# Row normalisation moved to the landing order, the output projection's second half begun with resident weight blocks, and stores issued ahead of fetches

### What is the reference?

```python
hx = _rmsnorm(x, norm_mix) * (1.0 + sc_m) + sh_m          # 2048 latent rows; the same for 256 context rows
p_x, q_x, k_x, v_x = _split_proj(hx @ w_in)
attn_x = _attend(q_x, k_all, v_all)
pool_x = _pool_mixer(p_x, pool_w, pool_scale)
mix_x = jnp.concatenate([pool_x, attn_x], axis=-1) @ w_out # output projection, 2048 x 2048
x = x + g_m * mix_x
hf = _rmsnorm(x, norm_ffn) * (1.0 + sc_f) + sh_f
x = x + g_f * ((silu(hf @ w_gate) * (hf @ w_up)) @ w_down)
return _rmsnorm(x, final_norm)
```

### What does the change do?

In the prologue each x_rows of tiles 8 to 17 moves to an earlier or later place among the copies of ScalarE and VectorE: tiles 8 to 11 between the first keep_u, 12 to 15 around keep_turned(2), 16 and 17 from the start of the second block to t = 14 of the first. In the output projection the order of the column blocks of hv = 0 becomes 3, 2, 0, 1; the weights of blocks 3 and 2 are the ones that hv = 1 left in SBUF, so 4 of 16 wo loads go, and wo rotates through four rooms where it had three. Sync issues the stores of tiles 0 to 3, two fetches, the stores of tiles 4 to 7, then six fetches; before, one fetch followed each store. Waits that named block 0 or 3 of hv = 0 now name the first or last block of the order (not all shown).

```diff
@@ -590,28 +590,32 @@
             for k in range(4, 8):
                 x_rows(k)
             keep_turned(1, range(8))
-            for t in range(0, FIRST_TILES, 2):
-                keep_u(0, t, t)
-            for k in range(8, 12):
-                x_rows(k)
+            x_rows(8)
+            x_rows(9)
+            keep_u(0, 0, 0)
+            x_rows(10)
+            keep_u(0, 2, 2)
+            x_rows(11)
+            keep_u(0, 4, 4)
+            keep_u(0, 6, 6)
+            x_rows(12)
             for t in range(FIRST_TILES, 16):
                 if t % 2 == 0:
                     keep_u(0, t, t % 4)
                 if t == 7:
                     keep_turned(2, range(8))
-                if t in (8, 9):
-                    x_rows(2 * t - 4)
-                    x_rows(2 * t - 3)
+                    x_rows(13)
+                    x_rows(14)
+                if t == 8:
+                    x_rows(15)
                 if t in (10, 11):
                     keep_turned(3, range(4 * (t - 10), 4 * (t - 10) + 4))
+                if t == 14:
+                    x_rows(16)
+                    x_rows(17)
             for t in range(16):
                 if t % 2 == 0:
-                    if t == 0:
-                        act.wait_ge(*row_ready.at(15))
                     keep_u(1, t, t % 4)
-                if t == 0:
-                    x_rows(16)
-                    x_rows(17)
                 if 1 <= t < 5:
                     keep_turned(4, (2 * t - 2, 2 * t - 1))
 
...
@@ -735,8 +739,13 @@
                 scale_win(0, c)
                 if c == 0:
                     keep_turned(1, range(8))
-            for t in range(1, FIRST_TILES, 2):
-                keep_u(0, t, t)
+            x_rows(8)
+            keep_u(0, 1, 1)
+            x_rows(9)
+            keep_u(0, 3, 3)
+            x_rows(10)
+            keep_u(0, 5, 5)
+            x_rows(11)
             dve.wait_ge(*gqk_in[0].at(0))
             dve.tensor_scalar(out=gqk[:, 0, :], in0=gqk[:, 0, :], scalar1=1.0 / math.sqrt(128.0), scalar2=None, op0=ALU.mult).then_inc(*gq_scaled.mark(0))
             for a in range(2):
...
@@ -1016,6 +1025,8 @@
         PAIR0 = (0, 6, 12, 18)
         H = 6
         DOWN_ORDER = (1, 2, 5, 6, 7, 3, 4)
+        OUT_ORDER = {1: (0, 1, 2, 3), 0: (3, 2, 0, 1)}
+        LAST = {hv: OUT_ORDER[hv][3] for hv in (1, 0)}
 
         def units_of(p, g):
 
...
@@ -1042,11 +1053,19 @@
             load(what)
             free.append((room_of[what], what))
 
-        for hv in (1, 0):
-            for n in range(4):
-                for kh in range(2):
-                    load_and_leave(("wo", hv, n, kh))
-        free.appendleft((4, ("gate row",)))
+        free.append((4, ("gate row",)))
+        for n in range(4):
+            for kh in range(2):
+                load(("wo", 1, n, kh))
+                if n < 2:
+                    free.append((room_of["wo", 1, n, kh], ("wo", 1, n, kh)))
+        for n in (3, 2):
+            for kh in range(2):
+                room_of["wo", 0, n, kh] = room_of["wo", 1, n, kh]
+                free.append((room_of["wo", 0, n, kh], ("wo", 0, n, kh)))
+        for n in (0, 1):
+            for kh in range(2):
+                load_and_leave(("wo", 0, n, kh))
         free.append((3, ("out done",)))
         for p in range(2):
             for g in range(4):
...
@@ -1148,7 +1167,8 @@
 
         def tensor_ffn(pe):
             def weights(*what):
-                pe.wait_ge(*w_in[room_of[what]].at(what))
+                landed = ("wo", 1) + what[2:] if what[0] == "wo" and what[2] in (2, 3) else what
+                pe.wait_ge(*w_in[room_of[what]].at(landed))
                 return room(*what)
 
             def out_part(hv, n, kh, slot, t):
...
@@ -1161,10 +1181,10 @@
                         pe.wait_ge(*o_scaled.at((31, t - 4)))
                     if t == 7:
                         pe.wait_ge(*o_kept.at(31))
-                elif kh == 0 and (hv, n) == (0, 0):
+                elif kh == 0 and (hv, n) == (0, OUT_ORDER[0][0]):
                     pe.wait_ge(*ffn_kept[t % 2].at((1, t // 4, 4 + t % 4)))
                 elif kh == 0:
-                    pe.wait_ge(*out_read.at((hv, n - 1, t)))
+                    pe.wait_ge(*out_read.at((hv, OUT_ORDER[hv][OUT_ORDER[hv].index(n) - 1], t)))
                 for kc in range(8):
                     m_ = pe.matmul(bank(t), lhsT=cat(kh * 8 + kc, c, c + 128), rhs=slot[:, kc, :], start=(kh == 0 and kc == 0), stop=(kh == 1 and kc == 7))
                 if kh == 1:
...
@@ -1339,27 +1359,28 @@
                         out_part(1, n, kh, slot, t)
             for hv in (1, 0):
                 if hv == 0:
-                    first = [weights("wo", 0, 0, kh) for kh in range(2)]
+                    n0 = OUT_ORDER[0][0]
+                    first = [weights("wo", 0, n0, kh) for kh in range(2)]
                     for kh in range(2):
                         for t in range(4):
-                            out_part(0, 0, kh, first[kh], t)
+                            out_part(0, n0, kh, first[kh], t)
                     turn(1, 1, range(8))
                     for kh in range(2):
                         for t in range(4, 8):
-                            out_part(0, 0, kh, first[kh], t)
-                    for n in (1, 2):
+                            out_part(0, n0, kh, first[kh], t)
+                    for n in OUT_ORDER[0][1:3]:
                         for kh in range(2):
                             slot = weights("wo", 0, n, kh)
                             for t in range(8):
                                 out_part(0, n, kh, slot, t)
-                halves = [weights("wo", hv, 3, kh) for kh in range(2)]
+                halves = [weights("wo", hv, LAST[hv], kh) for kh in range(2)]
                 for kh in range(2):
                     for t in range(4):
-                        out_part(hv, 3, kh, halves[kh], t)
+                        out_part(hv, LAST[hv], kh, halves[kh], t)
                 for t in range(4, 8):
-                    out_part(hv, 3, 0, halves[0], t)
+                    out_part(hv, LAST[hv], 0, halves[0], t)
                 for t in range(4, 8):
-                    out_part(hv, 3, 1, halves[1], t)
+                    out_part(hv, LAST[hv], 1, halves[1], t)
                     if t == 6:
                         turn(hv, 0, (0, 1, 2))
                 turn(hv, 0, (3, 4, 5, 6, 7))
...
@@ -1980,17 +2001,16 @@
                 fetch(1, t)
             for t in range(8):
                 keep_early(t)
-            for t in range(8):
-                keep(1, t, 1536)
-                if t >= 1:
-                    sp.wait_ge(*norm_rows[(t - 1) % 2].at((1, t - 1)))
-                    sp.wait_ge(*x1_early[(t - 1) % 4].at(t - 1))
-                    sp.wait_ge(*x1_out[(t - 1) % 4].at((1, t - 1)))
-                    fetch(0, t - 1)
-            sp.wait_ge(*norm_rows[1].at((1, 7)))
-            sp.wait_ge(*x1_early[3].at(7))
-            sp.wait_ge(*x1_out[3].at((1, 7)))
-            fetch(0, 7)
+            for step in (0, 1, 2, 3, "x0", "x1", 4, 5, 6, 7, "x2", "x3", "x4", "x5", "x6", "x7"):
+                if step in range(8):
+                    keep(1, step, 1536)
+                else:
+                    t = int(step[1])
+                    sp.wait_ge(*norm_rows[t % 2].at((1, t)))
+                    sp.wait_ge(*x1_early[t % 4].at(t))
+                    sp.wait_ge(*x1_out[t % 4].at((1, t)))
+                    fetch(0, t)
+            sp.wait_ge(*x1_in[1].at(("x", 0, 7)))
             sp.wait_ge(*ffn_kept[0].at((1, 1, 6)))
             sp.wait_ge(*ffn_kept[1].at((1, 1, 7)))
             for i, part in enumerate((CP, QT)):
```

More of the change, by code:

```diff
@@ L1081, in room_free @@
             elif kind == "out done":
-                eng.wait_ge(*resid_added.at(("o", 0, 3, 7)))
+                eng.wait_ge(*resid_added.at(("o", 0, LAST[0], 7)))
             elif kind == "wo":
@@ L1181, in turn @@
                         pe.wait_ge(*norm_rows[1].at((hv, 4 * s_ + 3)))
-                    pe.wait_ge(*(out_read.at((hv, 3, b)) if jp < nb else ffn_kept[jp % 2].at((hv, s_, jp - nb))))
+                    pe.wait_ge(*(out_read.at((hv, LAST[hv], b)) if jp < nb else ffn_kept[jp % 2].at((hv, s_, jp - nb))))
                     for half in range(2):
@@ L1203, in plain @@
                     elif w == 2:
-                        pe.wait_ge(*out_read.at((0, 3, b)))
+                        pe.wait_ge(*out_read.at((0, LAST[0], b)))
                     else:
@@ L1452, in copies @@
                 elif i == 0:
-                    act.wait_ge(*resid_added.at(("d", 0, 3, 3, TILES[7]) if p else ("o", 0, 3, 7)))
+                    act.wait_ge(*resid_added.at(("d", 0, 3, 3, TILES[7]) if p else ("o", 0, LAST[0], 7)))
                 if i > 0:
@@ L1507, in scalar_ffn @@
             for hv in (1, 0):
-                for n in range(3):
+                for n in OUT_ORDER[hv][0:3]:
                     for t in range(8):
```

(20 more changed lines are left out.)

### What does the profiler show before the change?

How to read it: one execution, slowest core, us unless ns; L and a number is a source line. 1 busy time by engine, 2 the same in 40 slices (tenths; PEclk the granted TensorE clock), 3 DMA queues, 4 the chain that set the end, 5 groups by cost and what they waited for, 6 DMA issues and landing times.

```text
span 2634.4 us, 41238 instructions; the slowest of 8 cores (2621.0 to 2634.4 us)
## 1 busy us (share of the span) xinstructions
PE 2502.2 (95%) x14292; PEld 1237.6 (47%) x14292; DVE 1700.2 (65%) x2522; ACT 903.3 (34%) x1559; POOL 170.0 (6%) x318
## 2 busy tenths in 40 slices
PE   2789998999999899999999999999999999999996
PEld 2444445666644444444444444444444444444443
DVE  2236577888434356565668658777766658667778
ACT  4232568898823333222211220223221220221123
POOL 1001220000100000000000000000000000000100
PEclk7799999999999999999999999999999999999998
DMA  9894115887647976446526534995827434643993
GB/s 225 201 179 88 33 32 163 274 286 260 191 112 182 260 163 147 73 72 112 92 49 121 92 65 79 190 212 133 182 49 124 89 65 82 111 84 61 167 183 131
DMA packets 54423, 356.46 MB, mean 135 GB/s; under 512 B 6304, under 2 KB 6608, under 8 KB 19664
## 3 DMA queue, kind: packets, MB, share of 16 engines
q0 software_dynamic: 30768, 222.50, 46.0%
q1 hardware_dynamic: 23456, 131.33, 14.5%
HBM read 499.70 MB, written 37.77 MB: 204 GB/s over the span
## 4 chain that ended last, share of the span: by engine, by line
PE 84%; DVE 6%; DMA 4%; issue 4%; ACT 2%; DVEq 0%; POOL 0%; another core or an unknown queue 0%; SPq 0%; ACTq 0%; POOLq 0%
PE ps L1247 22%; PE ps L1252 17%; PE ps L1327 15%; PE ps L361 10%; PE ps L1169 6%; PE ps L1332 4%; PE ps L490 3%; PE ps L471 3%; PE ps L1214 2%; DVE arena L868 2%; DMA x1keep<-arena 1%; DMA arena<-x 1%; DMA arena<-win 1%; ACT arena L570 1%; DVE arena L1800 1%
## 5 line engine op out<-in xcount | busy, mean ns | idle before, releaser
L1247 PE MATMUL ps<-arena 128*128 128x512 bf16 x2688 | 594.0, 379 | 3.0 <-DVE arena L1776 2.6
L1252 PE MATMUL ps<-arena 128*128 128x512 bf16 x2016 | 448.8, 379 | 0.0
L1327 PE MATMUL ps<-arena 128*128 128x512 bf16 x2016 | 436.1, 379 | 0.0
L1247 PEld LDWEIGHTS ps<-arena 128*128 128x128 bf16 x2688 | 262.7, 98 | 321.2 <-issue 5.3
L1252 PEld LDWEIGHTS ps<-arena 128*128 128x128 bf16 x2016 | 197.3, 98 | 237.9
L1327 PEld LDWEIGHTS ps<-arena 128*128 128x128 bf16 x2016 | 197.3, 98 | 237.9
L361 PE MATMUL ps<-arena 128*128 128x512 bf16 x1312 | 301.0, 387 | 6.0 <-DVE arena L702 6.0
L658 ACT ACTIVATE arena<-ps 128x1024 bf16<-128x1024 f32 x288 | 276.0, 1021 | 35.2 <-PE ps L471 30.8
L1169 PE MATMUL ps<-arena 128*128 128x512 bf16 x1024 | 223.9, 381 | 6.5 <-DVE arena L1565 6.5
L1662 DVE TENSOR_TENSOR arena<-arena 128x1024 bf16<-128x1024 bf16 x336 | 216.9, 686 | 8.8
L1457 ACT ACTIVATE arena<-ps 128x512 f32<-128x512 f32 x84 | 50.2, 597 | 470.5 <-PE ps L1247 470.5
(11 more groups left out here) (125 smaller groups left out, 2307.3 us busy)
## 6 DMA issues: line engine op xcount, KB each, us to landing
arena<-wgu POOLq DMA_DIRECT2D x88, 1024.0 KB, 10.1
arena<-wadat SPq DMA_DIRECT2D x64, 1024.0 KB, 7.1
arena<-wd POOLq DMA_DIRECT2D x48, 768.0 KB, 7.5
arena<-x POOLq DMA_DIRECT2D x16, 1024.0 KB, 18.9
arena<-wada POOLq DMA_DIRECT2D x8, 2048.0 KB, 31.8
arena<-x SPq DMA_DIRECT2D x16, 1024.0 KB, 7.1
arena<-wo POOLq DMA_DIRECT2D x16, 1024.0 KB, 11.3
arena<-x1keep POOLq DMA_DIRECT2D x16, 1024.0 KB, 11.5
```

The lines of the kernel that those rows point to most:

```text
L1247: m_ = pe.matmul(bank(base + j), lhsT=block[kc], rhs=moving[m][:, kc, :], start=(kc == 0), stop=(kc == 7))
L1252: m_ = pe.matmul(bank(base + j), lhsT=block[kc], rhs=moving[m][:, kc, :], start=False, stop=(kc == 7), skip_group_check=True)
L1327: m_ = pe.matmul(bank(4 * q + j), lhsT=tokens(m, fl, j), rhs=moves[:, fl, :], start=(fl == 0 and not more), stop=(fl == H - 1), skip_group ...
```

### How fast was the old version?

| | |
|---|---|
| time, median of 3 runs | 2637.42 us (2636.82 to 2643.85) |
| profiled execution, its own time | 2635.95 us |
| its span, slowest core | 2634.4 us |
| spans of the 8 cores | 2621.0 to 2634.4 us |
| mean granted TensorE clock | 0.979 to 0.983 |
| TensorE matmul busy | 2502.2 us (95%) |
| VectorE, ScalarE, GpSimd busy | 1700.2, 903.3, 170.0 us |
| chain that ended last | TensorE 84%, VectorE 6%, DMA 4%, issue 4%, ScalarE 2% |
| projection matmuls (L361) | x1312, 301.0 us, idle before them 6.0 us |
| output projection matmuls (L1169) | x1024, 223.9 us, idle before them 6.5 us |

### What was expected?

TensorE was taken as the bound: 14 us of prologue waits, 4 us of clock and 7 us in the output projection sum to 25 us, less 2 us for modulation weights and something for other cores; 2615 us, range 2607 to 2630.

### Did it help?

Change in run time: -1.0%.

The changed kernel took 2613.03 us (median; 2610.89 to 2614.99), a ratio to the kernel before of 0.9899, with a 95% interval of 0.9884 to 0.9913: 26.6 us of 2637.42 by the ratio, between 22.9 and 30.6 (the two medians themselves are 24.4 us apart; the ratio uses one more execution of the kernel before, of 2641.28 us). In some executions the cores of one die, or of both, show a lower granted clock and take some per cent longer, so the times, ratios and medians of this document are of the other executions only.

What follows compares the result with a forecast made beforehand.

Steps and rivals of the forecast that it cites:

- the 24 GB/s from 105 to 113 us: Prologue: low DMA rate, read as rows of tiles 8 to 11 landed but unscaled, the next loads waiting for those scalings.
- The clock: Prologue: a lower granted clock follows each gap; 64 transposes fall from 6.42 to about 3.9 us, 4 us over three gaps.
- all of the 8.05 us: Prologue: tiles 8 to 11, handled on landing, are ready before TensorE asks at 113 us, removing the 8.05 us wait.
- the 4.60 us wait: Prologue, tiles 12 to 15: loads start some 10 us earlier but TensorE asks earlier too; about 2.5 us stay.
- The 3.63 us wait: Prologue, tiles 16 and 17: they are then early, so the whole 3.63 us wait goes.
- The idle time removed: Prologue: the shortened or removed TensorE waits for rows of x were put at 14 us together.
- Modulation weights: Prologue: TensorE reaches these weights earlier, with the DMA queue full; 2 us taken off the gain.
- The output projection: Two 1 MB wo loads leave the x fetches, some 9 us of traffic; with the clock, 7 us gained.
- the stores ahead of the fetches: Output projection: moving stores ahead of fetches by itself was priced at nothing.
- The strongest case against: Held-back fetches of tiles 2 to 7 burst late, stalling TensorE 15 us more; prologue gain lost; 2648 us; slower 0.03.

### Why was the prediction right, and which of its steps missed?

The main cause of the measured gain of 26.6 us (ratio 0.9899, 0.9884 to 0.9913) is that TensorE, the bound of this kernel, no longer stands still for rows of x at four places: on core 0 it waited 8.05, 4.60 and 3.63 us in the prologue and 6.50 us in the output projection, and of these 1.36 us of the first is all that is left. With the prologue's part alone the kernel was 16.6 us faster (ratio 0.9937, 0.9918 to 0.9957). With the output projection's part added, the stretch of that projection fell from a mean of 269.2 us, with the prologue's part alone, to 259.5 us. Over all traces the mean of this stretch is 266.1 to 270.7 us in the six kernels with 16 weight loads, and 259.5 to 259.8 us in the three with 12.

**Each wait of the prologue comes from the place of its scaling in program order.** The prediction took each wait for the price of where a tile's x_rows (the sum of squares, the root and the scaling of 128 rows) stands in the programs of ScalarE and VectorE. It read the 24 GB/s from 105 to 113 us as a sign that the rows of tiles 8 to 11 were there and only not handled. That held: with tiles 8 to 11 alone moved, the wait of 8.05 us fell to 0.7 to 2.0 us, the waits of 4.60 and 3.63 us stayed to a hundredth, and the stretch lost 8.1 us. A profile shows such a case as a wait on an engine (VectorE, L685) whose input had landed, beside a DMA share near nothing. The Trainium skill, page "Perfetto Trace Analysis", section "Tensor Engine Instruction (MATMUL, LD_WEIGHTS)", says that ScalarE, VectorE and GpSimd execute strictly first in, first out; the trace agrees: ScalarE's x_rows of tile 8 began only at 110.03 us, behind four copies of matmul results, and at 99.88 us, as its row landed, once it stood ahead of them. ScalarE of core 0, before and after:

```profile
109.54 0.60 ACT L582 ACTIVATE arena<-ps 128x512 bf16<-128x512 f32 x1 [1.13 <-PE ps L361]
110.03 1.90 ACT L570 ACTIVATE arena<-arena 128x2048 bf16<-128x2048 f32 x1
```

```profile
99.88 1.91 ACT L570 ACTIVATE arena<-arena 128x2048 bf16<-128x2048 f32 x1 [32.74 <-DMA arena<-x]
```

**The clock.** The prediction added 4 us for the lower clock after gaps. On core 0 the prologue's stretch lost 18.2 us, of which 12.1 us is idle time (8.05 + 4.60 + 0.20 + 3.63 = 16.48 before, 0.70 + 0.33 + 0.33 + 0.20 + 2.78 = 4.34 after). The other 6.1 us is work that runs faster. The parts that a trace shows are 2.3 us in the 64 transposes (6.42 to 4.09 us), 2.1 us in the 32 transposes and 16 matmuls behind the second gap (3.57 + 4.31 to 2.16 + 3.62 us), and 1.3 us in the matmuls behind the third (1.80 + 4.89 to 1.75 + 3.61 us). The granted clock was 0.60 from 121 to 128 us before and 1.00 after. On core 0 this term was a third too small. Over six cores it was nearly right: the stretch lost 16.9 us, 12.2 us of it idle time, which leaves 4.7 us. That it comes near is in part luck, since only the 64 transposes were priced from a row, and since the changed kernel has a slow stretch of its own: behind its new wait of 2.78 us, which was not forecast, 20 matmuls took 4.48 us on four cores and 5.81 to 6.16 us on the four others. The Trainium skill, page "TensorE: Matmul & The Clock Gate", section "Wait — 56ns, not 53.3ns?", puts a back-to-back matmul with 128 columns at 106.7 ns at 1.2 GHz and 55.6 ns at 2.4 GHz; the trace's 6.42 us for 64 (100 ns each) and 1.50 us for 24 (62 ns each) lie near the two.

**Where the steps missed, and cancelled.** Tiles 8 to 11 were to be ready before TensorE asks, which would take away all of the 8.05 us; 0.6 to 1.8 us stayed, since the row of tile 11 landed only at 109.6 us on core 0 and its scaling ended at 113.5, after TensorE had asked at 113.1. Of the 4.60 us wait the prediction left 2.5 us standing; nothing was left, since the rows of tile 15 were scaled by 128.4 us, just before TensorE asked at 128.7. The 3.63 us wait was to go without a trace; it went, but VectorE now handled the two context tiles ahead of the last scaling of the second block's weights, and TensorE waited 2.78 us for that, on all eight cores. The idle time removed was 12.1 us where 14 us was forecast. That these misses are small in sum, and that the time came out within 2 us of the forecast, is luck in part: one error was 2.5 us too careful, the two others 0.6 to 1.8 and 2.78 us too hopeful.

**Modulation weights.** The prediction took 2 us off because TensorE would reach them earlier with the DMA queue full. In the changed kernel no core shows such a wait behind the 2.78 us one, and with the prologue's part alone three cores show 0.5 to 1.5 us. But the reason is that this wait held TensorE back: with the context rows moved behind the scaling it went, and TensorE waited 1.7 to 3.5 us for the load of modulation weights instead. The limit was where the prediction put it, hidden behind a wait that it had not seen.

**The output projection.** Forecast was 7 us from two fewer 1 MB loads among the fetches of x. On core 0 the stretch lost 8.7 us, of which 6.5 us is the wait; over six cores it lost 6.6 us against the trace of before, and 9.7 us against the kernel with the prologue's part alone, whose waits for x were longer (6.3 to 7.9 us, before 2.1 to 7.2); why they were longer no run shows. The cause is the dropped traffic. With the new order but all 16 weight loads, the wait for x was there on all eight cores (6.1 to 7.7 us), and a fetch of x took 9.9 to 12.0 us from issue to landing; with the same order and 12 loads there was no wait, and a fetch took 7.4 to 7.9 us. The two loads that matter are those that fell at 842 and 851 us on core 0, when the fetches begin; with them the third fetch also left 15 us later. A fourth room for the weights with all 16 loads gave nothing (ratio 0.9998, 0.9987 to 1.0009). Neither did the stores ahead of the fetches, as priced (ratio 0.999, 0.9979 to 1.0001). The Trainium skill, page "DMA: Bandwidth & Descriptors", section "Issuing engines are not separate DMA queues", says that transfers end on the same 16 engines and interleave whatever engine issued them; the trace agrees, since it is GpSimd's weight loads that slow Sync's fetches.

**The strongest case against** was a burst of held-back fetches that lands later and holds TensorE up. It did not come: with the stores first and all loads kept, the last six fetches left one by one on core 0, between 864 and 886 us, as before (866 to 888 us). Each took longer to land (13.0 us, before 9.9), and still the wait was 4.6 to 6.8 us on seven cores and absent on one, against 2.1 to 7.2 us before.

What stays open: the part of the clock in the gain is read from the traces, since no run removed idle time without it. The attention stretch varied from 521 to 529 us over the cores of the changed kernel, with waits of up to 5.3 us for a VectorE multiplication of the pooling mixer. On the three cores with the longest of these (5.3, 4.5 and 2.2 us) VectorE also waited longest for loads of the weights that it sums (5.8, 5.3 and 6.3 us, against 0.6 to 3.5 us on the others). But with the prologue's part alone a core had 2.9 us of the first and only 1.7 us of the second, so this hints at a cause and does not show one; no run tried it.

### What carries over to other kernels?

Where a bound engine waits for another engine whose data have landed long ago, look at what stands ahead of that instruction in its engine's program. Moving it adds no work, and the wait of one group of rows went without touching those of the others; but what it now stands ahead of can come late in its turn, as the last scaling of the weights did here (2.78 us). Before you book the gain, ask what the next limit behind the wait is: here a wait of 2.78 us hid another of about the same length, and removing the first alone gave nothing. Where transfers are late in a stretch with full DMA queues, dropping bytes helps (4 of 16 loads, by starting with the blocks still in SBUF); another buffer or another order of issue did not.

### What did the runs show of the hardware?

A gap of only 3.6 to 8 us was followed by a stretch at a lower granted clock: 0.60 from 121 to 128 us behind the gap of 8.05 us, and 16 matmuls in 4.89 us where they take 3.61 behind the one of 3.63 us (4.88 to 6.55 us over six cores). On core 0 the three gaps of the prologue cost 16.3 us of idle time and about 6 us of slower work; over six cores the slower work that went with them is 4.7 us.

Behind shorter waits the slowing came on some cores and not on others, and the length of the wait did not decide it. Behind the 2.78 us of the changed kernel four of eight cores ran 20 matmuls in 5.81 to 6.16 us where the others took 4.48. With the context rows moved behind the weight scaling, the 16 matmuls behind the wait for modulation weights took 5.30 to 5.85 us on five cores, one of them after a wait of only 1.72 us, and were not slowed on three, one of them after 2.40 us.

A 1 MB fetch that Sync issued took 7.4 to 7.9 us from issue to landing (medians of the eight cores) without weight loads of GpSimd at its start, and 9.9 to 12.0 us with two more of them.
